# An encoder step with product-key experts: tokens in two groups, and the turns of the gate matrix spread among the second group's work

## The chip, the cores and the metric

The kernel runs on one core of a Trainium2 chip. The metric is device time in microseconds of one launch, the median of several runs. TensorE is called PE, VectorE DVE, ScalarE ACT, GpSimd POOL, and SyncE, whose queue sends most DMAs, SP.

## The reference

One layer on 640 tokens of width 1024: 512 of a prompt and 8 x 16 of running samples with 256 cached rows each. Everything is float32.

```python
h = rmsnorm(x); z = h @ w_in                  # q, k, v, forget logits | q latent, kv latent, rope key
fo = attention of 8 fox heads x 64            # causal mask and a bias from cumsum(log sigmoid(forget))
mo = attention of 8 mla heads                 # low-rank keys and values, rotary part, mask by chunks of 64
x = x + concat(fo, mo) @ w_o
h = rmsnorm(x)
q = (h @ w_pq) in 8 heads x 256, each normalised
s1, s2 = q[:128] @ keys0.T, q[128:] @ keys1.T           # 128 scores each
(v1, i1), (v2, i2) = top_k(s1, 16), top_k(s2, 16)
sv, si = top_k(all 256 sums v1 + v2, 16)                # 16 of 16384 experts per head and token
e = i1[si // 16] * 128 + i2[si % 16]; g = softmax(sv)
x = x + sum over k of gelu(peer_u[e_k] . h) * g_k * peer_v[e_k]
y = rmsnorm(x)                                # and the new keys, values, logits and latents are outputs
```

## The kernel before, in words

The 640 tokens are five tiles of 128: tiles 0 to 3 are the prompt's, tile 4 the samples'. Every stage handles all five tiles and ends before the next one starts.

1. *Projections* (L837 to L908): x is loaded, normalised and multiplied with `w_in`, then queries and keys are made.
2. *Attention*: a plan of 40 units (L353 to L357). A unit is one pair of heads with one tile of queries, of kind `mla` or `fox` (16 each, with 128 to 512 keys), or one sample (8, among the others). PE's loop (L996) issues in step n the scores of unit n (L914), the transposes of the probabilities of unit n - 2 (L955) and the products with the values of unit n - 3 (L966). DVE takes row maxima and normalises (L1256, L1265), ACT does exponentials and copies transposes. In a sample the values are 24 matmuls of 32 columns (L988) and 6 more (L993).
3. *Out projection and norm* (L1011, L1020 and DVE L1297 to L1304), one tile after the other; `w_o` (4 MB) was loaded during attention.
4. *Queries and scores* of the 8 heads (L1044 and L1051 queries, L1076 scores, L1080 squares), in the order `QUERY_ORDER`. Behind them DVE chooses (`head_pair`, L1314): for each half of a head the 16 best of 128 scores, with MAX8, FIND_INDEX8 and MATCH_REPLACE8, then for a pair of heads the 16 best of the candidate sums, and two one-hots (L1382). POOL decodes these into indices (`decode`, L560).
5. *Gate matrix*: the choices of the first three tiles (`TD = 3`, 384 tokens) are transposed (L1090 to L1094). Then come 48 turns of 8 tokens (L1413): DVE builds two one-hots per token (`bsel` L1417, `asel` L1420 and L1425), PE multiplies them (L1108), ACT copies the result out (`evict`, L781), and SP stores it to memory, 2 MB per four turns (L465).
6. *Dense loop*, 128 blocks: for the first three tiles all 128 x 128 experts are computed densely, weighted with the gate matrix (L1125, L1141 to L1143). Beside it DVE handles the other two tiles with rows that POOL gathers by index (L1449, L1469, L1473). Before the loop x is folded into PSUM (L1116).
7. The last norm and the stores of y.

The order within each engine's queue is the order of the code: the loops of PE, ACT, DVE, POOL and SP are written out separately and meet through semaphores. `later`, `turn_choices`, `norm` and the others named below under the change are new. The lines that set the wait into the dense loop are these:

```python
pe.wait_ge(g_copied, CHUNKS * CHUNK // 4)                      # L1112
pe.wait_ge(dense_open, 4)                                      # L1113, DVE's after the last store
pe.wait_ge(hl_ready, 1)
for b in range(2 * TD):
    mm(ps[:, b], ident[:], x2[...], ...).then_inc(x2_folded, 1)  # L1116
...
sp.wait_ge(x2_folded, 2 * TD)                                  # L475, then the gate matrix and v blocks are loaded
```

Of the kernel before, what the change touches and what calls it, by code (L numbers as in the profile page):

```python
# [6 lines left out]
F32 = mybir.dt.float32  # L29
F32R = mybir.dt.float32r  # L30
# [39 lines left out]
CHUNKS = NTD // CHUNK  # L70

QUERY_ORDER = [("queries", 0), ("scores", 0), ("queries", 1), ("scores", 1)] + [
    (step, h + n) for h in range(2, PH, 2) for step in ("queries", "scores") for n in range(2)]
PARTS = 4
PART = CHUNK // PARTS
LAST_ORDER = [*range(TD, T), *range(TD)]


def peer_step_kernel(nc, t_in, t_out):

    base, end = 16512, 229344

    class Region:


        def __init__(self, at):
            self.at = at

        def __call__(self, name, shape, dtype=F32):
            size = int(np.prod(shape[1:])) * {F32: 4, F32R: 4, U32: 4, BF16: 2}[dtype]  # L90
            t = nc.alloc_sbuf_tensor_at(name, shape, dtype, offset=self.at)
            self.at += (size + 31) // 32 * 32
            assert self.at <= end, (name, self.at)
            return t

    with ExitStack() as ctx:
# [4 lines left out]
        r = Region(base)  # L101
        ident = r("ident", [P, P])
        ones = r("ones", [P, P])
        small = r("small", [P, 64])
        eps_col = r("eps_col", [P, 8])
        stat = r("stat", [P, 2, 6])
        late_at = r.at

        c_rope = r("c_rope", [P, 2, NT])
        c_rrow = r("c_rrow", [P, 2, T, ROPE // 2])  # L110
        selh = r("selh", [P, FH, P], BF16)
        selb = r("selb", [P, DB, P])
        cb = r("cb", [P, 3 * P + DS], BF16)
        gm = r("gm", [P, KD])
        bfb = r("bfb", [P, T, FH])
        gq = r("gq", [P, QL])
        gkv = r("gkv", [P, KVL])
        fv = r("fv", [P, T, FH * HD])
        zt_at = r.at
        zT = r("zT", [P, T, 4, P])  # L120
        fqT = r("fqT", [P, 4, NT])
        kt_at = r.at
        kT = r("kT", [P, 4, NT])
        ncT = r("ncT", [P, SEQ])
        nc3 = r("nc3", [P, SEQ], BF16)
        nc_mid = r("nc_mid", [P, SEQ], BF16)
        w_uv = r("w_uv", [P, MH * VD])
        wu_at = r.at
        w_uq = r("w_uq", [P, 2, MH, P])
        w_uk = r("w_uk", [P, MH, NOPE])  # L130
        w_ukT = r("w_ukT", [P, MH, P])
        zr_at = r.at
        zr = r("zr", [P, T, RW])
        r2_at = r.at
        krl = r("krl", [P, T, P])
        cqn = r("cqn", [P, T, QL])
        ckvn = r("ckvn", [P, T, KVL])
        fk = r("fk", [P, T, FH * HD])
        a_at = r.at

        z = Region(zr_at)
        qps = z("qps", [P, DB, MH, DS])
        qrs = z("qrs", [P, DB, MH, DS])
        assert z.at <= r2_at

        a1 = Region(a_at)
        hT = a1("hT", [P, KD, NT])
        wv_at = a1.at
        rmsb = a1("rmsb", [P, NT])
        rstdb = a1("rstdb", [P, NT])  # L150
        wr_at = a1.at
        wr = a1("wr", [P, KD, RW])
        wk_at = a1.at
        wk = a1("wk", [P, KD, FH * HD])
        wv = Region(wv_at)("wv", [P, KD, FH * HD])
        assert wv_at + 4 * KD * FH * HD <= wk_at
        sq = Region(a1.at)("sq", [P, KD, NT])
        wk_hi = a1("wk_hi", [P, KD, FH * HD], F32R)
        wq_hi = Region(a1.at - 4 * KD * FH * HD)("wq_hi", [P, KD, FH * HD], F32R)
        wq_at = a1.at  # L160
        wq = a1("wq", [P, KD, FH * HD])
        wr_hi = Region(a1.at)("wr_hi", [P, KD, RW], F32R)
        wv_hi = a1("wv_hi", [P, KD, FH * HD], F32R)
        h_lo = Region(a_at)("h_lo", [P, KD, NT], F32R)
        wr_lo = Region(wr_at)("wr_lo", [P, KD, RW], F32R)
        wk_lo = Region(wk_at)("wk_lo", [P, KD, FH * HD], F32R)
        wv_lo = Region(wv_at)("wv_lo", [P, KD, FH * HD], F32R)
        wq_lo = Region(wq_at)("wq_lo", [P, KD, FH * HD], F32R)
        h_hi2 = [Region(at)(f"h_hi{n}", [P, KD // 2, NT], F32R) for n, at in enumerate((zt_at, kt_at))]
# [5 lines left out]
        a2 = Region(a_at)  # L175
        qmT = a2("qmT", [P, MH, NT])
        kmT = a2("kmT", [P, MH, SEQ])
        vm = a2("vm", [P, TP, MH * VD])
        prob = a2("prob", [P, 6, SEQ])
        probT = a2("probT", [P, 2, 2, SEQ])  # L180
        qbd = a2("qbd", [P, 4, DB, 2, DS])
        oT = a2("oT", [P, 8, NT])
        latT = a2("latT", [P, MH, P])

        s1 = Region(wu_at)
        vs = s1("vs", [P, 2, 2, FH * HD])
        ckTs = s1("ckTs", [P, 2, L])
        krTs = s1("krTs", [P, 2, L])
        assert s1.at <= zr_at
        s2 = Region(r2_at)  # L190
        kTs = s2("kTs", [P, 2, 4, L])
        vn = s2("vn", [P, 2, FH * HD])
        ckr = s2("ckr", [P, 2, 2, KVL])
        ckn = s2("ckn", [P, 2, KVL])
        lfs = s2("lfs", [P, L])
        ncS = s2("ncS", [P, L])
        assert s2.at <= a_at

        l1 = Region(late_at)
        x2 = l1("x2", [P, T, D])  # L200
        h2_at = l1.at
        h2 = l1("h2", [P, T, D])
        gfin = l1("gfin", [P, D])
        gate = l1("gate", [P, T, SEL])
        eidx = l1("eidx", [P, TG * SEL], U32)
        iota = l1("iota", [P, NK])
        gsum = l1("gsum", [P, 2, T * PH])
        ix = l1("ix", [P, PER, GROUP], U32)
        e_at = l1.at
        e1 = l1("e1", [P, T, SEL])  # L210
        e2 = l1("e2", [P, T, SEL])
        gap = l1("gap", [P, T, SEL])
        g_at = l1.at
        gffn = l1("gffn", [P, D])
        h2T = l1("h2T", [P, KD, NT])
        wpq = l1("wpq", [P, 2, KD, 2 * P])
        assert l1.at <= a_at
        l2 = Region(a_at)
        w_o = l2("w_o", [P, 8, D])
        assert l2.at <= a_at + 4 * MH * (NT + SEQ)  # L220
        top_at = end - 2 * 4 * KD * NTD
        hd = Region(top_at)
        hh = hd("hh", [P, KD, NTD], F32R)
        hl = hd("hl", [P, KD, NTD], F32R)

        l3 = Region(a_at)
        pq = l3("pq", [P, 2, 2, NT])
        pq2 = l3("pq2", [P, 2, 2, NT])
        keysT = l3("keysT", [P, 2 * PH, NK])
        scb = l3("scb", [P, 2, T, 2, NK])  # L230
        rt = l3("rt", [P, 2, 8])
        rs = l3("rs", [P, 2, 8])
        sr = l3("sr", [P, 2, T, 2, NK])
        cand_at = l3.at
        cand = l3("cand", [P, 2, T, CAND])
        candr = l3("candr", [P, 2, T, CAND])
        onehot = l3("onehot", [P, 2, T, TK, TK])
        onehot2 = Region(cand_at)("onehot2", [P, 2, T, TK, TK])
        assert TK * TK <= 2 * CAND
        v16 = l3("v16", [P, 2, T, 2, TK])  # L240
        i16 = l3("i16", [P, 2, T, 2, TK], U32)
        i16f = l3("i16f", [P, 2, T, 2, TK])
        cv = l3("cv", [P, 2, T, TK])
        ci = l3("ci", [P, 2, T, TK], U32)
        hi = l3("hi", [P, 2, T, TK], U32)
        lo = l3("lo", [P, 2, T, TK], U32)
        outer = l3("outer", [P, 2, T, TK], U32)
        assert l3.at <= top_at

        k9 = Region(g_at)  # L250
        i1T = k9("i1T", [P, NTD])
        i2T = k9("i2T", [P, NTD])
        gT = k9("gT", [P, NTD])
        bsel = k9("bsel", [P, PARTS, PART, NK])
        asel = k9("asel", [P, PARTS, PART, NK])
        stage = k9("stage", [P, 2, NK, CHUNK])
        assert k9.at <= top_at

        assert h2_at == late_at + 4 * T * D
        rows5 = Region(late_at)("gbuf", [P, 2, T * D])  # L260
        gbuf = rows5[:, :, 0:STEPS * NTD].rearrange("p a (c k t) -> p a c k t", c=CHUNKS, k=STEPS)
        assert TD * D >= STEPS * NTD
        z0 = Region(e_at)
        dots = z0("dots", [P, PER, GROUP])
        gelu = z0("gelu", [P, PER, GROUP])
        wts = z0("wts", [P, PER, GROUP])
        actv = z0("actv", [P, 2, NTD])
        assert z0.at <= g_at
        k10 = Region(g_at)
        vbuf = k10("vbuf", [P, PER, GROUP, D])  # L270
        v_at = k10.at
        vb = k10("vb", [P, PER, D])
        vl = Region(v_at)("vl", [P, PER, D], F32R)
        vh = k10("vh", [P, 2, D], F32R)
        ga = k10("ga", [P, 2, NTD])
        acth = k10("acth", [P, 2, NTD], F32R)
        actl = k10("actl", [P, 2, NTD], F32R)

# [66 lines left out]


        wait_carrier = sem("wait_carrier")

# [1233 lines left out]
```

## Time and profile before

| | us |
|---|---|
| median of 3 runs (lowest, highest) | 1989.03 (1985.73, 1989.65) |
| the profiled execution's own time | 1997.39 |
| its span, first to last instruction | 1995.6 |
| busy PE, DVE, ACT, POOL | 1816.5, 1557.1, 768.4, 906.7 |
| mean granted clock of PE | 0.94 |

The page of the profile divides the span into 40 slices of 50 us. Counted from 0, PE is busy at 8 tenths or more everywhere but in slices 0 and 13 to 18, DVE is at 5 tenths or below until slice 9 and at 8 or more from slice 12 on but for one, and the granted clock of PE, in tenths, is below 9 in slices 0, 4 to 7, 11 to 14 and 18. A granted clock of 1.00 is 2.4 GHz, 0.50 is 1.2 GHz. A busy share says only that an engine works; which engine bounds a stretch is read from the stretch itself.

### The profile page before, as it was taken

Reading aid. Unit: us, or ns where it says so; the run is one execution under the profiler, and the core shown is the slowest. Engines: PE = TensorE matmul, PEld = TensorE weight load, DVE = VectorE, ACT = ScalarE, POOL = GpSimd, SP = SyncE. Lnnn points to the kernel's source line nnn. Section 1 sums busy time; section 2 is a strip of 40 time slices with the busy share of each in tenths; the row PEclk is TensorE's granted clock in tenths of the full one; section 3 lists DMA queues with packets and bytes.
Section 4 is the critical chain, followed back from the end, with each engine's and each line's share of the span. In section 5 each row is a group of like instructions: output and inputs, shape, how many; then the busy total and the mean of one; then the engine's idle time right before and its main releaser. Section 6 shows DMA issues by size and latency. Waiting matters only on the chain.

```text
span 1995.6 us, 28371 instructions
## 1 busy us (share of the span) xinstructions
PE 1816.5 (91%) x9103; PEld 1479.4 (74%) x9103; DVE 1557.1 (78%) x3225; ACT 768.4 (39%) x1250; POOL 906.7 (45%) x731
## 2 busy tenths in 40 slices
PE   6999999999899607657999999999999999999998
PEld 4882566645566406655999999999999999999997
DVE  5305343322678889985999999999999999999999
ACT  4321543302111109982434443444344434443443
POOL 0003000000044441004777777777777777777772
PEclk8999887799988759998999999999999999999999
DMA  6110214021110005448999999999999999999994
GB/s 242 43 62 2 84 56 169 33 85 42 43 32 34 1 28 204 185 184 294 392 391 410 404 401 404 400 403 404 398 410 404 395 404 410 403 404 404 410 404 197
DMA packets 159308, 502.60 MB, mean 252 GB/s; under 512 B 17776, under 2 KB 51504, under 8 KB 155536
## 3 DMA queue, kind: packets, MB, share of 16 engines
q0 software_dynamic: 73728, 268.47, 34.2%
q1 hardware_dynamic: 85520, 233.42, 30.5%
q8 instruction: 27, 0.44, 0.1%
q14 instruction: 33, 0.27, 0.0%
HBM read 470.99 MB, written 30.84 MB: 251 GB/s over the span
## 4 chain that ended last, share of the span: by engine, by line
PE 82%; DVE 12%; ACT 2%; issue 2%; DMA 1%; SPq 0%; DVEq 0%; ACTq 0%
PE ps L1125 25%; PE ps L1141 9%; PE ps L1142 9%; PE ps L1143 9%; PE ps L1044 6%; DVE asel L1425 4%; PE ps L1020 3%; DVE bsel L1417 3%; PE ps L863 2%; PE ps L864 2%; PE ps L865 2%; PE ps L963 2%; PE ps L1051 1%; PE ps L988 1%; PE ps L977 1%
## 5 line engine op out<-in xcount | busy, mean ns | idle before, releaser
L552 POOL DMA_INDIRECT vbuf<-in_peer_v,ix x256 | 373.8, 1460 | 221.6 <-DMA gate_matrix<-stage 143.9
L552 POOL DMA_INDIRECT ubuf<-in_peer_u,ix x256 | 371.4, 1451 | 156.4 <-POOL ix L607 109.3
L1141 PE MATMUL ps<-hh,uh 128*128 128x384 f32 x1024 | 346.3, 338 | 10.5 <-DVE ul L1166 10.4
L1142 PE MATMUL ps<-hl,uh 128*128 128x384 f32 x1024 | 345.2, 337 | 0.0
L1143 PE MATMUL ps<-hh,ul 128*128 128x384 f32 x1024 | 344.9, 337 | 0.0
L1449 DVE SCALAR_TENSOR_TENSOR ubuf<-ubuf,h 128x1024 f32<-128x1024 f32 x256 | 302.8, 1221 | 1.1 <-issue 1.1
L1125 PE MATMUL ps<-vh,acth 128*128 128x512 f32 x774 | 240.9, 392 | 0.0
L1125 PE MATMUL ps<-vh,actl 128*128 128x512 f32 x774 | 239.8, 391 | 0.0
L1125 PE MATMUL ps<-vl,acth 128*128 128x512 f32 x774 | 239.7, 391 | 0.0
L1141 PEld LDWEIGHTS ps<-hh,uh 128*128 128x128 f32 x1024 | 193.2, 189 | 17.4 <-DVE ul L1166 12.4
L1142 PEld LDWEIGHTS ps<-hl,uh 128*128 128x128 f32 x1024 | 193.2, 189 | 5.0 <-issue 0.2
L809 ACT ACTIVATE vh<-vb 128x1024 fp32r<-128x1024 f32 x128 | 135.7, 1060 | 154.1 <-PE ps L1125 153.5
L1143 PEld LDWEIGHTS ps<-hh,ul 128*128 128x128 f32 x1024 | 193.2, 189 | 0.0
L1166 DVE TENSOR_TENSOR vl<-vb,vh 128x1024 fp32r<-128x1024 f32 x128 | 156.4, 1222 | 39.3 <-ACT vh L809 28.0
L574 POOL TENSOR_TENSOR onehot<-onehot,i16f 128x2560 f32<-128x2560 f32 x7 | 48.3, 6897 | 301.9 <-DVE onehot L1382 301.9
L1125 PEld LDWEIGHTS ps<-vl,acth 128*128 128x128 f32 x774 | 145.3, 188 | 32.8
L1125 PEld LDWEIGHTS ps<-vh,actl 128*128 128x128 f32 x774 | 145.2, 188 | 31.7
L1469 DVE SCALAR_TENSOR_TENSOR x<-vbuf,wts,x 128x1024 f32 x128 | 163.9, 1280 | 0.0
L1473 DVE SCALAR_TENSOR_TENSOR x<-vbuf,wts,x 128x1024 f32 x128 | 163.8, 1280 | 0.0
L1166 DVE TENSOR_TENSOR ul<-ub,uh 128x1024 fp32r<-128x1024 f32 x129 | 157.4, 1220 | 4.8 <-ACT uh L799 4.8
L1125 PEld LDWEIGHTS ps<-vh,acth 128*128 128x128 f32 x774 | 143.5, 188 | 21.7
L1108 PE MATMUL ps<-asel,bsel 128*128 128x128 f32 x768 | 100.4, 285 | 46.3 <-DVE asel L1425 46.3
(291 smaller groups left out, 2859.5 us busy)
## 6 DMA issues: line engine op xcount, KB each, us to landing
ub<-in_peer_uT SPq DMA_DIRECT2D x129, 512.0 KB
vb<-in_peer_v SPq DMA_DIRECT2D x128, 512.0 KB
gate_matrix<-stage SPq DMA_DIRECT2D x12, 2048.0 KB, 6.3
gbuf<-gate_matrix SPq DMA_DIRECT2D x64, 384.0 KB
wpq<-in_wpq SPq DMA_DIRECT2D x8, 1024.0 KB, 4.9
kTs<-in_past_k SPq DMA_DIRECT2D x8, 512.0 KB, 4.4
vs<-in_past_v SPq DMA_DIRECT2D x8, 512.0 KB, 4.9
w_o<-in_w_o SPq DMA_DIRECT2D x1, 4096.0 KB, 13.6
```

Of the source, the lines that this page charges most:

```text
L552: nc.gpsimd.indirect_dma_start(out=dst[:, slot, e, :], out_offset=None, in_=t_in[table], in_offset=bass.IndirectOffsetOnAxis(ix[:, slot, e ...
L809: A(vh[:, s % 2], vb[:, s], ACT.Copy).then_inc(vh_ready, 1)
L1044: mm(ps[:, c], wpq[:, h % 2, k, c * P:(c + 1) * P], h2T[:, k, 0:SEQ], start=(k == 0), stop=(k == KD - 1))
L1108: last = mm(ps[:, g, k * P:(k + 1) * P], bsel[:, q, tok], asel[:, q, tok], start=True, stop=True)
L1125: ins = mm(ps[:, 2 * d + half], a[:, d * P:(d + 1) * P], v[:, half * 512:(half + 1) * 512], start=False, stop=last_block and n == 2, skip_ ...
L1141: mm(ps[:, 6 + slot, 0:NTD], uh[:, slot, k], hh[:, k], start=(k == 0), stop=False)
L1142: mm(ps[:, 6 + slot, 0:NTD], uh[:, slot, k], hl[:, k], start=False, stop=False)
L1143: last = mm(ps[:, 6 + slot, 0:NTD], ul[:, s, k], hh[:, k], start=False, stop=(k == KD - 1))
L1166: V.tensor_tensor(low, full, high.bitcast(F32), ALU.subtract).then_inc(done, 1)
L1449: ins = V.scalar_tensor_tensor(out=ubuf[:, s, e], in0=ubuf[:, s, e], scalar=1.0, in1=row(h2), op0=ALU.mult, op1=ALU.mult, accum_out=dots[: ...
L1469: V.scalar_tensor_tensor(out=row(x2), in0=vbuf[:, s, 0], scalar=wts[:, s, 0:1], in1=row(x2), op0=ALU.mult, op1=ALU.add).then_inc(half_done, 1)
L1473: V.scalar_tensor_tensor(out=row(x2), in0=vbuf[:, s, 1], scalar=wts[:, s, 1:2], in1=row(x2), op0=ALU.mult, op1=ALU.add).then_inc(acc_done, 1)
```

## The change: what it does

The tokens are handled in two groups: X, tiles 0 to 2, those that the dense loop takes, and Y, tiles 3 and 4. X goes through attention, out projection, queries, scores and choices first. Then Y's attention follows (4 mla units of tile 3, then 4 fox units and the 8 samples), then Y's out projection, queries, scores and choices. X's gate matrix is made in between: 13 of its 48 turns beside the last 12 attention units, 10 beside Y's out projection and first queries, and three behind each of Y's 8 heads, with one left for the end; so four turns stand behind the last head's own choices. X's last pair of heads is chosen piecewise, 20 steps ahead of each of the 4 mla units.

With this go other addresses for most tiles (a table `AT` in place of the stacked regions), a second loading of `w_o`, `keysT` and the 8 `wpq` for Y, two buffers in place of four for a turn, double banks for queries and scores, and the stores of the gate matrix on ACT's queue. The dense loop has the same instructions. The core of the diff (the projections, the gather and dense loops and the end are the same but for names):

```diff
-        for m in range(32):
-            plan.append(("mla" if m < 16 else "fox", m % 16 // 4, (3, 0, 2, 1)[m % 4]))
-            plan += [("sample", b, 0) for b in range(DB) if 5 + 7 * b // 2 == m + 1]
+TILES = [(0, 1, 2), (3, 4)]
+PLAN = [(kind, c, i) for kind in ("mla", "fox") for c in range(4) for i in (2, 0, 1)]
+FIRST = len(PLAN)
+PLAN += [("mla", c, 3) for c in range(4)]
+FOX_AGAIN = len(PLAN)
+for c in range(4):
+    PLAN += [("fox", c, 3), ("sample", 2 * c, 0), ("sample", 2 * c + 1, 0)]
+GATES_FROM = FOX_AGAIN + 2
+IN_SLOTS = ALL + 3 - GATES_FROM
+IN_STEP = 20
...
+        def later():
+            turn = IN_SLOTS
+            behind = {("start", 0): 3, ("out", 3): 1, ("out", 4): 1, ("normed", 3): 1, ("normed", 4): 1, ("queries", 0): 1,
+                      ("scores", 0): 1, ("queries", 1): 1}
+            stages = [("start", 0), ("up", 0), ("out", 3), ("out", 4), ("normed", 3), ("normed", 4),
+                      ("queries", 0), ("scores", 0), ("queries", 1), ("scores", 1)]
+            for h in range(PH):
+                stages.append(("half", h))
+                if h + 2 < PH:
+                    stages += [("queries", h + 2), ("scores", h + 2)]
+                behind[stages[-1]] = 3
+                if h % 2 == 1:
+                    stages.append(("pair", h // 2))
+            behind["pair", PH // 2 - 1] = TURNS
+            for stage_ in stages:
+                yield stage_
+                for _ in range(min(behind.get(stage_, 0), TURNS + 1 - turn)):
+                    yield "gates", turn
+                    turn += 1
...
+            # SP
+            sp.wait_ge(pv_done, ALL)
+            load_out_weights(1)
+            load_rows(1)
+            load_query_weights(1, 0)
...
+            # PE
+            def turn_choices():
+                pe.wait_ge(topk_done, 1)
+                pe.wait_ge(decoded, PH)
...
+            for n in range(FIRST, ALL + 3):
+                if n < ALL:
+                    scores(n)
+                if n == FOX_AGAIN:
+                    turn_choices()
+                if FIRST + 2 <= n < ALL + 2:
+                    transpose_probabilities(n - 2)
+                if n > GATES_FROM:
+                    sum_gates(n - GATES_FROM - 1)
+                if n >= FIRST + 3:
+                    values(n - 3)
+            for stage_, x in later():
+                if stage_ == "gates":
+                    sum_gates(x - 1)
...
-            pe.wait_ge(g_copied, CHUNKS * CHUNK // 4)
-            pe.wait_ge(dense_open, 4)
-            pe.wait_ge(hl_ready, 1)
             for b in range(2 * TD):
                 mm(ps[:, b], ident[:], ...).then_inc(x2_folded, 1)
+            pe.wait_ge(g_copied, 2 * TURNS)
+            pe.wait_ge(dense_open, 4)
+            pe.wait_ge(hl_ready, 1)
...
+            # DVE
+            def make_gates(k):
+                if k >= 2:
+                    dve.wait_ge(sel_used, 2 * k - 2)
...
+            for n_ in range(FIRST, ALL + 4):
+                if n_ < FOX_AGAIN:
+                    for _ in range(IN_STEP):
+                        next(remaining, None)
+                if n_ == FOX_AGAIN:
+                    for _ in remaining:
+                        pass
+                    dve.sem_inc(gap_ready, 1)
+                    gate_values(0)
+                if n_ < ALL:
+                    row_max(n_)
+                if FIRST + 1 <= n_ <= ALL:
+                    normalise(n_ - 1)
+                k = n_ - GATES_FROM
+                if 0 <= k < IN_SLOTS:
+                    make_gates(k)
+                if n_ >= FIRST + 4:
+                    copy_out(n_ - 4)
```

PE, ACT and DVE each walk through `later()` in the same order and do their own part of each stage; a turn's sum on PE (`sum_gates`) comes one place behind its making on DVE.

## Rows read from the trace of the kernel before

**Rows 1.** Stretches: length, busy us (x instructions) of each engine, granted clock, DMA share, GB/s.

```profile
207.00:393.00 186.00, 180.95 (x1104) 120.96 (x1102) 77.37 (x233) 76.66 (x213) 4.96 (x24) 0.79 0.25 83
...
466.00:675.00 209.00, 190.79 (x800) 122.74 (x800) 145.57 (x774) 33.64 (x47) 53.52 (x25) 0.90 0.10 36
675.00:748.00 73.00, 12.89 (x57) 12.11 (x58) 64.42 (x275) 7.09 (x13) 42.06 (x26) 0.51 0.06 17
748.00:890.00 142.00, 98.54 (x761) 89.63 (x760) 140.04 (x375) 128.46 (x189) 5.75 (x5) 0.99 0.45 187
...
927.00:1980.00 1053.00, 1052.92 (x5323) 957.54 (x5324) 1019.02 (x1400) 441.76 (x667) 770.15 (x620) 1.00 1.00 394
```

**Rows 2.** Timeline, last gate turn: start, us, engine line, operation.

```profile
884.57 2.05 PE L1108 MATMUL ps<-asel,bsel 128*128 128x128 f32 x16 [0.96 <-DVE asel L1425]
884.93 1.23 DVE L1417 TENSOR_TENSOR bsel<-iota,i2T 128x1024 f32<-128x1024 f32 x1
```

**Rows 3.** Timeline of DVE, the last two heads' choices.

```profile
676.61 0.19 DVE L1344 RECIPROCAL rs<-rt 128x5 f32<-128x5 f32 x1 [3.09 <-ACT rt L760]
...
702.66 0.56 DVE L1353 TENSOR_TENSOR v<-v,rs 128x160 f32<-128x160 f32 x2
...
723.49 2.82 DVE L1382 TENSOR_TENSOR onehot<-hi,iota 128x2560 f32<-128x2560 uint32 x1
```

**Rows 4.** Chain that ended last: one head's queries, scores, squares.

```profile
598.65 13.97 PE ps L1044 x32
...
616.20 2.23 PE ps L1076 x20
618.43 2.14 PE ps L1080 x20
```

**Rows 5.** Chain in the attention: scores, transposes, values; a sample's scores and values.

```profile
220.60 1.91 PE ps L928 x4
...
223.54 0.59 PE ps L947 x8
...
226.12 0.58 PE ps L963 x4
...
228.15 0.88 PE ps L963 x8
...
231.76 1.02 PE ps L977 x16
...
234.06 3.38 PE ps L988 x24
237.45 1.05 PE ps L993 x6
```

**Rows 6.** Timeline: out projection of a tile; norm of the last tile.

```profile
450.88 13.90 PE L1020 MATMUL ps<-w_o,oT 128*128 128x512 f32 x32
...
464.82 1.22 DVE L1297 TENSOR_TENSOR x<-x,ps 128x1024 f32<-128x1024 f32 x1 [10.27 <-PE ps L1020]
...
467.87 1.29 DVE L1304 SCALAR_TENSOR_TENSOR h<-x,small,gffn 128x1024 f32<-128x1024 f32 x1
```

**Rows 7.** Timeline of POOL, one decode of five tiles, its first and last operation.

```profile
571.02 5.61 POOL L574 TENSOR_TENSOR onehot<-onehot,i16f 128x2560 f32<-128x2560 f32 x1
...
582.55 0.60 POOL L578 TENSOR_TENSOR e<-onehot 128x80 f32 x2 [0.25 <-POOL onehot L576]
```

**Rows 8.** Two stretches at the first sample's values (columns of Rows 1).

```profile
236.00:238.00 2.00, 2.00 (x14) 1.74 (x13) 0.00 (x0) 0.00 (x0) 0.00 (x0) 1.00 0.00 0
246.00:248.00 2.00, 2.00 (x4) 0.81 (x3) 0.69 (x1) 0.21 (x1) 0.00 (x0) 0.50 0.00 0
```

**Rows 9.** DMA issues: KB each, median us to landing.

```profile
w_o<-in_w_o SPq DMA_DIRECT2D x1, 4096.0 KB, 13.6
```

**Rows 10.** Timeline into the dense loop: the fold, the second block's first matmul.

```profile
901.38 6.91 PE L1116 MATMUL ps<-x,ident 128*128 128x512 f32 x12 [11.74 <-issue]
...
926.94 0.69 PE L1141 MATMUL ps<-hh,uh 128*128 128x384 f32 x1 [10.37 <-DVE ul L1166]
```

More of the change, by code:

```diff
@@ L160, in peer_step_kernel @@
[L160 to L169, printed above, removed]
+        ident = tile("ident", [P, P])
@@ L212, in peer_step_kernel @@
[L212 to L226, printed above, removed]
@@ new lines, in peer_step_kernel @@
+        asel = tile("asel", [P, 2, PART, NK])
+        stage = [tile(f"stage{k}", [P, NK, CHUNK]) for k in range(2)]
+        x2s, gates = GR[1].x2, GR[1].gate
+        gbuf = tile("gbuf", [P, 2, CHUNKS, STEPS, CHUNK])
+        ubuf = [tile(f"ubuf{s}", [P, GROUP, D]) for s in range(PER)]
+        vbuf = [tile(f"vbuf{s}", [P, GROUP, D]) for s in range(PER)]
+        ub = [tile(f"ub{s}", [P, KD, P]) for s in range(PER)]
+        ul = [tile(f"ul{s}", [P, KD, P], F32R, at=f"ub{s}") for s in range(PER)]
@@ L726, in _ @@
+            for n_ in range(FIRST + 2):
+                if n_ < FIRST:
                     exponentials(n_)
@@ new lines, in queries @@
+            def queries(g, h):
+                x, out = GR[g], query_bank(g, h)
+                pe.wait_ge(wpq_loaded[h % 2], 16 * (PH // 2 * g + h // 2 + 1))
+                if h == 0:
+                    pe.wait_ge(h2t_copied, 2 * (TILES[g][-1] + 1))
+                    pe.wait_ge(x2_ready, TILES[g][-1] + 1)
+                if h >= 2:
+                    pe.wait_ge(pq_copied, PH * g + h - 1)
+                for c in range(2):
+                    for k in range(KD):
+                        last = mm(out[:, c], x.wpq[h % 2][:, k, c * P:(c + 1) * P], x.h2T[:, k, :],
+                                  start=(k == 0), stop=(k == KD - 1))
+                last.then_inc(pq_done, 1)
@@ new lines, in _ @@
+            for stage_, x in later():
+                if stage_ == "gates":
+                    sum_gates(x - 1)
+                elif stage_ == "up":
+                    pe.wait_ge(o_copied, 8 + ALL - FIRST)
+                    for h in range(MH):
+                        last = mm(ps[64 * (h % 2):64 * (h % 2) + 64, 0, (h // 2) * P:(h // 2 + 1) * P],
+                                  w_uv[:, h * VD:(h + 1) * VD], latT[:, h], start=True, stop=True)
+                    last.then_inc(up_done, 1)
+                elif stage_ == "out":
+                    project_out(x)
+                elif stage_ == "normed":
+                    transpose_h2(x)
+                elif stage_ == "queries":
+                    queries(1, x)
+                elif stage_ == "scores":
+                    key_scores(1, x)
```

1332 lines of the change are left out of this document (705 added, 627 removed), and 8 rows, old and new, of the table AT.

## The prediction

> **What bounds the kernel now.** I read the stretches of the span first [rows 1]. From 927 us on, the dense loop runs with PE busy 1052.9 of 1053 us at a granted clock of 1.00; the change leaves its instructions as they are, so it stays at 1053. What can move is the 681 us between 207 (end of the projections) and 888 (end of the last gate turn). There the bound changes hands. Attention is PE's (181 of 186 us busy, granted clock 0.79), and so are the heads' queries and scores (191 of 209 us). Then PE has nothing to do for a tail of 73 us, in which DVE alone finishes the last two heads, and the gate matrix is DVE's (140 of 142 us). The idea that the trace invites is to lay DVE's 73 + 142 us beside PE's 186 + 209. The question is how much of that survives the waits between the two.
>
> **The prices.** One gate turn is 142/48 = 3.0 us of DVE; its 16 PE records take 2.05 us [rows 2]. One head's choices over five token tiles take 13.0 us (676.61 to 702.66 is two of them), the pair's part 23.7 us (702.66 until the second one-hot's 2.82 us end) [rows 3]; they go with the tiles, so for three tiles 7.9 and 15.0, for two 5.3 and 10.7 (an estimate: scaled, plus about 1 us for small operations that don't shrink). One head on PE: 13.97 us for 512 columns, 2.23 for scores, 2.14 for squares [rows 4]; for three tiles 10.5 + 1.3 + 1.3 = 13.1, for two 7.0 + 0.9 + 0.9 = 8.8. An attention unit with 512 keys at full clock: 1.91 scores, 0.88 transposes, 1.02 values [rows 5], and the others by their keys. A sample: 2.6 scores (223.54 to 226.12), 0.7 transposes, and 3.38 + 1.05 values [rows 5], 7.6 in all.
>
> **The stages of the changed kernel, one after the other.**
>
> *To 207 us:* the same instructions with other addresses. Nothing, at most a us either way, as the layouts alone differ.
>
> *Attention of the first three tiles, 24 units.* Their keys per triple are 384 + 128 + 256 = 1.5 times 512, so PE has 1.5 x (1.91 + 0.88 + 1.02) = 5.7 us for three units, a little over 46 for all. At the 0.79 of [rows 1] that is 59; no sample disturbs here, but ACT and DVE have about as much per unit, so I keep it. With 10 us of start and drain the stage ends at 277 (270 to 295).
>
> *Out projection:* 3 x 13.9 us [rows 6] and two sets of transposes of a good us each, 44; then the last tile's norm, 4.3 us from the start of the addition to h2 (464.82 to 469.16) [rows 6], and its transposes and copies, about 2. Before, the next queries covered it; now nothing does. To 327 or 328, say 327.
>
> *Eight heads of three tiles:* 8 x 13.1 = 105, two uncovered copies of about 2 us, by the 0.90 that this stage has [rows 1]: 121, to 448. DVE's three pairs (3 x 30.8 = 92 us) follow behind the scores and end at about the same time. PE bounds it.
>
> *The last pair among four units of 512 keys:* DVE has 30.8 us and three units' maxima and normalisation, some 8 us: the one-hots stand at 486. **Here a new wait appears.** PE's turn of the choices waits for POOL to decode both one-hots of this pair; one decode of five tiles took 12.1 us (571.02 to 583.15) [rows 7], of three about 7.5, so two end near 500. Behind that wait stand, on PE, the scores of the next unit and all that follows, and DVE behind these. With the turn and its copies: 503.
>
> *Twelve units with twelve gate turns on PE.* Four fox units of about 3.6 us and eight samples, less what was already done and plus the transposes and values still in flight, 78; 12 turns of about 1.9, 23; together 101 at full clock. DVE has under 6 us per step here, so PE bounds it, and its clock decides. In 207 to 393 the clock was 0.79 although PE was never idle [rows 1]: 42% of 186 us, or 78 us, at the lower level (1.2 GHz), and there were eight samples, so 9.8 us for each. The windows around the first show it: 1.00 while its 24 small matmuls run, 0.50 eight us after they ended, with PE busy 2.00 of 2.00 us in both [rows 8]. Here two samples in a row follow one fox unit: per triple 24.5 us of work, two lower stretches that each cost 4.9: 34.3, a factor of 1.40. 101 x 1.4 = 141, to 644.
>
> The Trainium skill (TensorE: Matmul & The Clock Gate, "What's actually happening") has the clock follow how busy PE has been. Read plainly, a PE with no gaps keeps 2.4 GHz and this stage takes the 101 us; the rows above, with PE full and the clock down, speak against it.
>
> *The second group's out projection.* SP sends for w_o again only when the last values are done: 13.6 us for 4 MB [rows 9]. Three turns (9 us) cover part. Then two projections of 13.9 with a turn between, the norm of 4.3, turns, the low part of h, and first queries, where turn k on DVE waits for turn k-2 on PE and that stands behind queries on PE. In order: w_o at +15, first projection to +30, second to +46, norm +50, two turns and the low part +60, first queries to +67, two heads' scores and the turns between to +84. To 728.
>
> *Eight heads of two tiles with three turns each.* On PE queries, the copy, scores and the owed turn take 7.0 + 1.4 + 1.8 + 2.0 = 12.2; only then may DVE make its second and third turn. With the next sums 16.5, and 1.5 for lower clock after PE's gaps: 18. Where a pair's choices come in, DVE has 10.7 + 5.3 + 9 = 25. Four stages of 18, three of 25, a last one of 14, the last pair 10.7 and one turn 3: 174 to 176. The last gate turn ends at **904**, against 888 before.
>
> *Into the dense loop.* Before, 38.9 us pass from the last turn (it starts at 884.93 [rows 2] and takes its 3.0, so 888.0) to the second block's matmuls (926.94), with the fold of x, 6.9 us, between the store and the loads [rows 10]. Now the fold runs beside the store: 32. The first ub load, the exponentials, eidx and the eight u gathers, all early before, come now in that gap, beside the store and the vb load; I cost them at nothing, and at up to 10 if the DMAs collide. A second loading of wpq and keysT hides under heads; the stores' change from SP's queue to ACT's costs an issue per 2 MB.
>
> **The sum.** +16 at the gates, -7 behind them: **+9 us** on the profiled 1997.4 (span 1995.6 and 1.8 around it). That run lay 8.4 over the median of 1989.0, so I say **1998**.
>
> **The rivals.**
> 1. *PE keeps its clock among the samples* because the gate sums between them fill its array (faster). For: in the gate stage PE was busy 98.5 of 142 us and had 0.99 [rows 1]. Against: the samples' 9.8 us each. It decides below a factor of about 1.3: at 1.0 the stage takes 101, 40 less: 1958. This is also what the skill's rule would give. Chance 0.22.
> 2. *The queues fit better:* the two-tile heads take only DVE's own 8 x 5.3 + 4 x 10.7 + 25 x 3 = 160, the projection 76, the three-tile heads 112: 16 + 8 + 9 less, 1965. For: turns can run ahead by two. Against: turn k waits behind queries, eight times. Chance 0.14.
> 3. *PE falls to the lower clock in the two-tile heads* since it is idle some 7 us beside each pair: queries of 14 instead of 7 in the four short stages and sums of 4: about 40 more, 2038. For: 0.51 in the tail [rows 1], when PE idled. Against: the 0.99 of the gate stage. Chance 0.15.
>
> My forecast has the remaining 0.49. A measurement of this kernel can tell about 0.2%, 4 us, from no change; the forecast's own range, 1985 to 2020, holds some of that: 0.12 of its 0.49 lies within, 0.37 above. So faster 0.22 + 0.14 = 0.36, same 0.12, slower 0.37 + 0.15 = 0.52. Faster and slower both hold much, so the range is wide: 1955 (rival 1) to 2040 (rival 3).
>
> **What would show it.** PE waiting some 10 us for POOL's second decode, where the choices are turned; granted clock near 0.7 among the twelve units (1.0 and 100 us: rival 1); DVE waiting for gate sums in the head stages, 18 and 25 us alternating; PE idle some 4 us for w_o; a gap of about 32 us before the second block. If the dense loop is longer than 1053 us, or the first 207 us change, the reasoning is wrong.

## The result and the profile after

The changed kernel takes 2011.75 us (median of 4 runs, 2011.1 to 2022.97) against 1989.18 beside it: a ratio of 1.0131, with a 95% interval of 1.0093 to 1.0168. It is 22.6 us slower. The profiled execution took 2011.1 us, its span is 2008.9: 13.3 more than the span of 1995.6 before.

The stretches of its span, cut where its stages end; columns as in [rows 1].

```profile
206.00:266.00 60.00, 54.18 (x433) 36.17 (x434) 38.83 (x128) 40.73 (x124) 0.00 (x0) 0.97 0.26 106
266.00:314.00 48.00, 44.11 (x120) 20.58 (x119) 11.71 (x15) 3.79 (x9) 0.00 (x0) 1.00 0.07 24
314.00:422.00 108.00, 104.01 (x430) 68.73 (x431) 78.97 (x453) 20.30 (x37) 31.65 (x24) 0.98 0.23 79
422.00:481.00 59.00, 21.88 (x78) 10.83 (x77) 55.60 (x214) 12.25 (x30) 33.61 (x30) 0.68 0.15 47
481.00:610.00 129.00, 128.29 (x795) 99.34 (x794) 65.89 (x192) 57.37 (x119) 4.58 (x18) 0.79 0.33 111
610.00:668.00 58.00, 48.15 (x205) 30.74 (x205) 29.87 (x62) 21.52 (x32) 0.00 (x0) 0.90 0.39 153
668.00:882.00 214.00, 135.51 (x838) 123.39 (x836) 184.37 (x680) 88.48 (x148) 43.18 (x42) 0.84 0.28 108
882.00:930.00 48.00, 21.09 (x71) 16.26 (x72) 13.09 (x21) 10.72 (x12) 18.35 (x20) 0.68 0.92 356
930.00:1992.00 1062.00, 1062.00 (x5316) 962.27 (x5316) 1021.63 (x1397) 447.13 (x665) 796.98 (x620) 1.00 1.00 390
```

The first group's attention (206 to 266), out projection (to 314), heads (to 422) and last pair (to 481), the twelve units with turns (to 610), the second group's projection (to 668) and heads (to 882), the way into the dense loop, and the loop. In the first group's attention, without samples, the clock is 0.97 and in its heads 0.98, where [rows 1] had 0.79 and 0.90; among the samples it is 0.79, as it was. DVE has 184 of 214 us in the second group's heads, more than any other engine.

The chain of waits from the last turn to the second block, start, us, what:

```profile
875.57 3.28 DVE bsel L1510
...
882.08 3.77 PE ps L1163 x16
...
886.94 7.86 DMA gate_matrix<-stage
...
901.09 5.76 SPq L505
...
907.05 17.76 DMA vb<-in_peer_v
...
929.70 0.69 PE ps L1242
```

The last turn's DVE work ends at 882.5, at 888.0 before [rows 2]: 5.5 us earlier. From there to the second block's first matmul 47.2 us pass, 38.9 before (926.94 [rows 10] less 888.0): 8.3 more. From that matmul to the last of the loop and of the values behind it 1071.0 us pass, 1059.9 before: 11.1 more. The tail is 0.6 shorter. Together 13.3.

Is the profiled execution of before a fair base for the 5.5? Three kernels below leave everything ahead of the dense loop as it was before. In them the first out projection began at 387.6, 388.0 and 386.3, not at 393.3, and the last turn ended at 878.3, 878.7 and 873.8, not at 888.0. One of them, the first; columns as above:

```profile
207.00:387.00 180.00, 175.08 (x1108) 119.16 (x1106) 77.07 (x233) 76.90 (x213) 4.97 (x24) 0.82 0.26 86
```

The attention that [rows 1] shows in 186 us at 0.79 takes 180 here at 0.82, and the heads, from the first queries to the last scores, 210.7 us instead of 214.8. So the profiled execution of before, 8.4 us over its median, spent the excess ahead of the gates. Against the mean of the three (876.9) the last turn of the changed kernel ends 5.6 us later; its gap is 7.5 us longer than theirs (39.7). 5.6 + 7.5 + 11.1 - 0.6 is 23.6, close to the 22.6 of the medians.

### The profile page after: what moved, and what is told of

Its sections match the earlier page's. It is cut to its first block, busy times and chain, and to the rows that moved or that the text cites. A ratio compares the mean times of both kernels' runs of the same rounds, so it can differ in the third digit from the quotient of the medians.

```text
span 2008.9 us, 28008 instructions
## 1 busy us (share of the span) xinstructions
PE 1812.3 (90%) x9103; PEld 1501.9 (75%) x9103; DVE 1586.6 (79%) x3299; ACT 772.0 (38%) x1277; POOL 950.0 (47%) x779
## 4 chain that ended last, share of the span: by engine, by line
PE 81%; DVE 13%; DMA 2%; ACT 2%; issue 1%; POOL 1%; SPq 1%; DVEq 0%; ACTq 0%; POOLq 0%
PE ps L1226 26%; PE ps L1242 9%; PE ps L1243 9%; PE ps L1244 9%; PE ps L1119 4%; PE ps L1163 4%; PE ps L1094 4%; PE ps L944 2%; PE ps L945 2%; PE ps L946 2%; PE ps L1075 1%; PE ps L1051 1%; DVE bsel L1510 1%; DVE asel L1517 1%; DMA vb<-in_peer_v 1%
## 5 line engine op out<-in xcount | busy, mean ns | idle before, releaser
L628 POOL DMA_INDIRECT ubuf<-in_peer_u,ix x256 | 381.0, 1488 | 156.2 <-POOL ix L653 109.1
L628 POOL DMA_INDIRECT vbuf<-in_peer_v,ix x256 | 393.0, 1535 | 78.0 <-issue 78.0
L1242 PE MATMUL ps<-hh,uh 128*128 128x384 f32 x1024 | 349.4, 341 | 26.8 <-DVE ul L1266 19.7
L1612 DVE SCALAR_TENSOR_TENSOR ubuf<-ubuf,h2Y 128x1024 f32<-128x1024 f32 x256 | 302.8, 1221 | 1.1 <-issue 1.1
L1163 PE MATMUL ps<-asel,bsel 128*128 128x128 f32 x768 | 116.3, 315 | 76.6 <-DVE asel L1517 55.6
L1163 PEld LDWEIGHTS ps<-asel,bsel 128*128 128x128 f32 x768 | 110.1, 227 | 82.4 <-issue 81.9
L1632 DVE SCALAR_TENSOR_TENSOR x2Y<-vbuf,wts,x2Y 128x1024 f32 x128 | 163.8, 1280 | 0.0
L1636 DVE SCALAR_TENSOR_TENSOR x2Y<-vbuf,wts,x2Y 128x1024 f32 x128 | 163.8, 1280 | 0.0
```

The costliest lines, as they stand in the source:

```text
L628: nc.gpsimd.indirect_dma_start(out=dst[slot][:, e, :], out_offset=None, in_=t_in[table], in_offset=bass.IndirectOffsetOnAxis(ix[:, slot, e ...
L1163: last = mm(ps[:, 6 + half, j * P:(j + 1) * P], bsel[:, k % 2, tok], asel[:, k % 2, tok], start=True, stop=True)
L1242: mm(ps[:, 6 + slot, 0:NTD], uh[slot][:, k], hh[:, k], start=(k == 0), stop=False)
L1612: ins = V.scalar_tensor_tensor(out=ubuf[s][:, e], in0=ubuf[s][:, e], scalar=1.0, in1=row(h2Y), op0=ALU.mult, op1=ALU.mult, accum_out=dots[ ...
L1632: V.scalar_tensor_tensor(out=row(x2s), in0=vbuf[s][:, 0], scalar=wts[:, s, 0:1], in1=row(x2s), op0=ALU.mult, op1=ALU.add).then_inc(half_do ...
L1636: V.scalar_tensor_tensor(out=row(x2s), in0=vbuf[s][:, 1], scalar=wts[:, s, 1:2], in1=row(x2s), op0=ALU.mult, op1=ALU.add).then_inc(acc_don ...
```

## The experiments

The median of the kernel before, measured anew beside each group of runs, lies between 1988.7 and 1990.8. A few us between two medians therefore say little; where the 95% intervals of two ratios overlap, what follows rests on the traces. The ratio of the changed kernel is 1.0131 (1.0093 to 1.0168).

### What lengthens the dense loop

The loop's instructions are the same, PE is full in both kernels, the clock is 1.00. The 18 matmuls of a block's values in the chain of waits, start and us, first of the kernel before, then of the changed one:

```profile
1307.17 4.12 PE ps L1125 x18
...
1315.46 4.12 PE ps L1125 x18
```

```profile
1305.27 4.18 PE ps L1226 x18
...
1313.67 4.18 PE ps L1226 x18
...
1322.06 4.18 PE ps L1226 x18
...
1330.43 4.16 PE ps L1226 x18
...
1338.79 4.18 PE ps L1226 x18
...
1347.19 4.18 PE ps L1226 x18
```

A block takes 8.29 us before. After, it takes 8.40, 8.39, 8.37, 8.36 and then 8.40 again, and so through the whole loop: a pattern that repeats to the hundredth, with the four buffers of ul and vl. That points to something that stands fixed, such as where the tiles lie, and not to transfers that come and go. Three kernels made from the one before, run once each, test that; what is compared is the loop in the trace, at a clock of 1.00 in all of them. The first moves two tiles:

```diff
-        hd = Region(top_at)
+        hd = Region(top_at - 224)
```

> The kernel before, with the two halves of the dense input (hh, hl) 224 bytes lower, so that their addresses leave the same remainder by 512 as in the changed kernel; nothing else is touched. Theory A: the dense loop of the changed kernel is 10.9 us longer (second block's first matmul to last matmul: 1062.6 against 1051.7 us) because of where its tiles lie; PE is 100.00 us busy of 100 in both, with 503 matmuls in the changed kernel and 508 here. If it is the place of hh and hl, the 24 matmuls of a block that read them go from 4.16 us towards the 4.21 us of the changed kernel, while the 18 others stay at 4.12: the loop gets 4 to 6 us longer. Theory B: the longer loop comes from something else (other tiles' places, the transfers, the order of instructions): the loop stays at 1051.7 within 0.5 us.

(The 1051.7 and 1062.6 of this text and the next count to the last matmul that reads hh, 8.2 us short of the 1059.9 and 1071.0 used elsewhere.)

```profile
1307.27 4.08 PE ps L1125 x18
...
1315.59 4.08 PE ps L1125 x18
```

The block takes 8.32 us: 4.24 for the 24 matmuls with hh and hl, and 4.08, not 4.12, for the 18 others, whose operands stayed where they were. The loop takes 1062.7, 2.8 more, less than the 4 to 6 of theory A. Places matter, but the two kinds are not independent: what one loses the other partly gets back.

```diff
+        k10.at += 64
         vh = k10("vh", [P, 2, D], F32R)
+        k10.at += 448
...
+        k10.at += 128
         actl = k10("actl", [P, 2, NTD], F32R)
...
+        k10.at += 448
         uh = k10("uh", [P, 2, KD, P], F32R)
```

> The kernel before, with hh and hl left in place and the dense loop's other operands moved by 64 to 512 bytes, so that vh, acth, actl and uh leave the remainders by 512 that they have in the changed kernel (384, 320, 448, 256 instead of 320 for all). Theory A, if it is these tiles: the 18 matmuls of a block that take vh, vl, acth and actl go from 4.12 us towards 4.18 and the 24 others from 4.16 towards 4.21, the loop from 1051.7 towards 1062: 5 to 11 us longer. If only the place of hh and hl matters, or theory B holds (not the addresses): 1051.7 within 0.5 us.

```profile
1302.19 4.17 PE ps L1129 x18
...
1310.58 4.17 PE ps L1129 x18
```

8.39 us a block, 4.22 and 4.17; the loop takes 1071.5. Pads of 64 to 448 bytes in the kernel before give it the whole loss of the changed kernel. A third place for hh and hl:

```diff
-        hd = Region(top_at)
+        hd = Region(top_at - 160)
```

> The kernel before, with hh and hl 160 bytes lower, so that every operand of the dense loop leaves the same remainder (320) by 512. With hh and hl at 480 a block takes 4.17 us for its 24 matmuls with hh or hl and 4.12 for the 18 others (mean of start to start over the loop); at 256 it took 4.24 and 4.08. If the distance between the remainders of the two operands of a matmul is what counts, distance 0 should be as regular as the 18 others are, where all are at 320 (227 ns a matmul): 4.15 to 4.17 and 4.08 to 4.12. If only odd multiples of 32 are good (hh at 480 against 320 lies 160 away, at 256 it lies 64 away), 4.20 to 4.24.

```profile
1301.83 4.12 PE ps L1125 x18
...
1310.14 4.12 PE ps L1125 x18
```

8.31 us, 4.19 and 4.12: the first part lies between the two answers that the text allowed, so neither of its two rules, the distance between the remainders or odd multiples of 32, is shown. The other way round, in the changed kernel, 22 tiles move (the text says 21) so that every operand of the loop has the remainder by 512 of the kernel before. Entries of the table, gathered from its lines:

```diff
-    "hh": 30976, "x2Y": 43264, "hl": 59648, "uh0": 80128, "uh1": 84224, "vh": 165248, "actl": 197056, "ub3": 224704,
+    "hh": 31200, "x2Y": 43488, "hl": 60384, "uh0": 81216, "uh1": 85312, "vh": 165184, "actl": 196928, "ub3": 225088,
...
```

> The changed kernel with 21 tiles at other addresses, 64 to 1088 bytes away, so that each operand of the dense loop leaves the remainder by 512 that it has in the kernel before (uh, ul, vh, vl, acth, actl 320; hh, hl 480); the absolute addresses and their order stay those of the changed kernel. In the kernel before, moving operands by 64 to 512 bytes lengthened the loop from 1059.9 to 1071.5 us (first matmul of the second block to the last matmul's end), the 1071.0 of the changed kernel. Theory A: the remainders decide; then a block takes 8.29 us again instead of 8.38, the loop 1059 to 1061, and the whole is 10 to 12 us shorter. Theory B: it is the absolute place or the order of the tiles: the loop stays at 1069 to 1072.

```profile
1302.49 4.12 PE ps L1226 x18
...
1310.77 4.12 PE ps L1226 x18
```

8.29 us again, 4.17 and 4.12, and the loop takes 1059.0. The kernel takes 2000.67 us, 11.1 less than the changed one (1.006 of before, 1.0033 to 1.0088). Theory A is shown for these two layouts: with the same places within 512 bytes the loop takes the same time, though the tiles lie elsewhere in memory. Whether a smaller step than 512 would do, and what in PE's reading of its operands makes it so, was not tried and stays open.

### What the turns cost in the second group's heads

DVE and POOL in the changed kernel, timeline around 742 us: start, us, engine, line, operation, operands.

```profile
742.57 2.34 POOL L588 TENSOR_TENSOR onehotY<-onehotY,i16fY 128x1024 f32<-128x1024 f32 x1
742.59 3.40 DVE L1510 TENSOR_TENSOR bsel<-iota,i2T 128x1024 f32<-128x1024 f32 x1
744.98 3.45 POOL L591 TENSOR_TENSOR onehotY<-onehotY 128x512 f32<-128x512 f32 x3
745.91 1.47 DVE L1512 TENSOR_TENSOR asel<-iota,i1T 128x256 f32<-128x256 f32 x1
747.30 2.30 DVE L1517 TENSOR_SCALAR asel<-iota,i1T,gT 128x128 f32<-128x128 f32 x6
...
749.52 1.21 DVE L1510 TENSOR_TENSOR bsel<-iota,i2T 128x1024 f32<-128x1024 f32 x1
```

The bsel at 742.59 starts 0.02 us behind a product of POOL's decode and takes 3.40 us; the next one, at 749.52, has POOL idle and takes 1.21. 3.40 is the 2.32 that POOL still needs and about one bsel. The small asel behind it takes 1.47 instead of the 0.43 of the last turn before, the six single ones 2.30 instead of 1.64. The Trainium skill (SBUF — State Buffer, "Who interferes with whom") says that a DVE instruction with two inputs in SBUF contends with a GpSimd instruction that reads SBUF, and calls the ports that they share an exclusive lock. The trace agrees, by these 3.40 against 1.21 us. In the whole changed kernel the four bsel beside a decode took 3.39 us on average, the 44 others 1.22. TENSOR_SCALAR was held up too: four products of the normalisation beside a decode took 2.4 us on average, 12 others 0.49. The top-16 searches kept their 0.28 us beside the same decodes.

```diff
-                behind[stages[-1]] = 3
+                behind[stages[-1]] = (3, 6, 0, 6, 0, 6, 0, 4)[h]
```

> The changed kernel with the turns behind the second group's heads dealt out otherwise: 3, 6, 0, 6, 0, 6, 0, 4 instead of three behind each head, so that no turn stands where POOL decodes a pair. In the changed kernel four turns stood there, and in each bsel took 3.39 us instead of 1.22, the two-token asel 1.47 instead of 0.42, and the six single ones 2.0 instead of 1.6 together: 15.6 us of DVE over the four, in a stage where DVE is 95 to 98 percent busy. Theory: DVE and POOL hinder each other there, DVE bounds the stage, so the last turn ends 11 to 15 us earlier (at 868 to 871 us instead of 882.4) and the whole gets as much shorter. Rival 1: the bunched turns wait for PE's sums, which stand behind queries; then the gain is given back, -3 to +6 us. Rival 2: POOL's decode slows whatever DVE does beside it (the candidate search of the next head); then nothing changes, within 3 us, and other groups of DVE show longer means.

The gate operations of that stretch (668 to 890), grouped: count, busy us, mean ns, idle time before. First of this kernel, then of the changed one:

```profile
L1510 DVE TENSOR_TENSOR bsel<-iota,i2T 128x1024 f32<-128x1024 f32 x29 | 35.4, 1222 | 19.1 <-PE ps L1163 18.9
L1512 DVE TENSOR_TENSOR asel<-iota,i1T 128x256 f32<-128x256 f32 x29 | 12.2, 420 | 0.0
```

```profile
L1510 DVE TENSOR_TENSOR bsel<-iota,i2T 128x1024 f32<-128x1024 f32 x29 | 44.1, 1520 | 26.6 <-PE ps L1163 26.3
L1512 DVE TENSOR_TENSOR asel<-iota,i1T 128x256 f32<-128x256 f32 x29 | 16.3, 562 | 0.0
```

The bsel is at 1222 ns throughout; no group of DVE's searches got longer, so rival 2 falls. DVE's idle time before bsel, waiting for PE's sums, went from 26.6 to 19.1 us, so rival 1 falls too: bunched turns wait less, not more. The second block begins at 906.5 instead of 929.7, 23.2 earlier. Of these, 15.6 are what POOL's decode had held up (four turns of about 7.0 us instead of 3.1) and 7.5 are those waits; about 2 are given back, since the last pair's own product on DVE now meets POOL's decode (3.25 us instead of 1.21). The edit does one thing more: the last turn no longer stands behind the last pair, so its sums, copy and store, until 894.8 in the changed kernel, no longer end the chain. From the pair's one-hots (start of L1486) to DVE's first step behind the store (acth, L1597) 21.8 us pass in the changed kernel and 11.3 here, which gives some 5.5 beside the turn itself. This part was not tried by itself. And 3.7 are lost ahead of it all, as this execution's first choices of the second group began at 687.7, not at 684.0. The kernel takes 1984.97 us, 26.8 less than the changed one and 0.9975 (0.9956 to 0.9994) of before. My 11 to 15 had only the first part.

### What lengthens the way into the loop

```diff
-            for s in range(PER):
-                for e in range(GROUP):
-                    gather(ubuf, "peer_u", s, e, u_loaded)
+            for e in range(GROUP):
+                gather(ubuf, "peer_u", 0, e, u_loaded)
...
             for s in range(PER):
+                if s == 1:
+                    pool.wait_ge(vb_loaded[0], 16)
+                for e in range(GROUP):
+                    if s >= 1:
+                        gather(ubuf, "peer_u", s, e, u_loaded)
                 for e in range(GROUP):
                     gather(vbuf, "peer_v", s, e, v_loaded)
```

> The changed kernel with the first row gathers in another order: only the two for the first block are issued at once; those of the next three blocks (6 for u, 6 for v, 512 KB each) wait until the first vb has landed. In the changed kernel the last turn's end to the second block's first matmul took 47.3 us, before 38.9; the first vb landed 17.76 us after its issue (before: 8.83), and SP's issue of ub took 5.76 us. Theory: the eight gathers for u, done long before in the kernel before, now share the DMA engines (about 400 GB/s, so 4 MB are some 10 us) with the store, gbuf, ub and vb. Then with 3 MB of them and 3 MB of v out of the way vb lands 9 to 13 us earlier, and the stretch of 47.3 us falls to 34 to 39. Rival 1: the delay is in the queue's issues, not in bytes: under 3 us. Rival 2: the held gathers are late for the second to fourth block; then a wait of DVE for u or v of 3 to 8 us appears behind them and half the gain is given back.

Its chain, start, us, what:

```profile
905.49 1.10 SPq L505
...
906.80 7.85 DMA vb<-in_peer_v
...
919.54 0.69 PE ps L1246
```

SP's issue of ub takes 1.10 us instead of 5.76, vb lands after 7.85 instead of 17.76, and the gap falls from 47.2 to 34.9. 1999.97 us, 11.8 less than the changed kernel (1.0066 of before, 1.0041 to 1.0091). The theory stands: the row gathers in flight made the loads late. No wait for the held rows of more than 1.3 us appeared behind it.

### Two smaller waits

```diff
+            sp.wait_ge(s_done, 2 * ALL)
+            load_out_weight(0)
+            load_rows(1)
+            sp.wait_ge(pv_done, ALL - 2)
+            load_out_weight(1)
             sp.wait_ge(pv_done, ALL)
-            load_out_weights(1)
-            load_rows(1)
+            load_out_weight(2)
+            load_out_weight(3)
```

> The changed kernel with half of the second loading of the out projection's weights, and the second group's rows of x, sent for when the last sample's scores (and the last other unit's values) are done instead of after the last values. In the changed kernel the load ends the chain there for 11.28 us (612.26 to 623.5). Theory: the transfer of 4 MB sets the projection's start, 13.6 us for all of it; with 2 MB of it sent some 20 us ahead the wait falls by 5 to 7 us, and the second projection starts that much earlier. Since turns of the gate matrix fill DVE meanwhile and the rest of the group is a chain, the whole gets 4 to 7 us shorter. Rival: DVE's turns, of which a fixed number must be made by the end, bound that stretch; then the gain reappears as DVE's idle time before the first queries' choices is shorter but its turns wait longer: under 2 us.

2008.18 us, 3.6 less (1.0085, 1.0053 to 1.0116): a little under the forecast, and not clear of the changed kernel's interval. The chain shows what became of the wait:

```profile
615.79 1.17 DVE bsel L1518
...
619.09 2.05 PE ps L1171 x16
621.14 1.02 PE ps L1208 x16
622.16 13.93 PE ps L1102 x32
```

The load no longer ends it. A turn on DVE, its sums on PE and the samples' own up-projection now hold the first projection until 622.16, 10.2 us behind the last values (612.0); in the changed kernel it was 13.9 (609.7 to 623.6).

```diff
+TURN_AT = FOX_AGAIN + 1
...
-                if n == FOX_AGAIN:
+                if n == TURN_AT:
                     turn_choices()
```

> The changed kernel with the first group's choices turned by PE one attention unit later; the first gate turn stays where it was. In the changed kernel PE waited 10.07 us for POOL's decode (until 480.75) with the next unit's scores queued behind, and DVE then 8.36 us for PE. Theory: with a sample's scores ahead of that wait, DVE, ACT and PE have a unit to work on meanwhile, and the twelve units end 4 to 8 us earlier; so does the whole. Rival: POOL's decode holds up DVE beside it (two products of the normalisation took 4.19 and 5.21 us there, 0.88 elsewhere for the pair), so the unit that is let in only waits on DVE: under 2 us.

2005.54 us, 6.2 less (1.0092, 1.0065 to 1.0119); these intervals overlap too, but the trace shows the last sample's values ending 8.0 us earlier. PE's wait for POOL fell from 10.1 to 4.1 us. The twelve units, from the choices' turn to the last sample's values, columns as in [rows 1], first of the changed kernel, then of this one:

```profile
480.74:609.69 128.95, 128.24 (x794) 99.30 (x794) 65.64 (x190) 57.37 (x119) 4.58 (x18) 0.79 0.33 110
```

```profile
481.04:601.70 120.66, 119.95 (x755) 93.25 (x755) 63.38 (x184) 55.05 (x114) 4.39 (x18) 0.81 0.33 112
```

### All five together

> The changed kernel with the five edits together: turns dealt out 3, 6, 0, 6, 0, 6, 0, 4; first gathers of the second to fourth block held until the first vb has landed; the dense loop's operands at the places by 512 of the kernel before; half of the second loading of the out projection's weights early; choices turned one unit later. Alone they gave 26.8, 11.8, 11.1, 3.6 and 6.2 us against the changed kernel's 2011.75. Theory: they lie in stretches that follow one another (units, projection, heads, the way into the dense loop, the loop), each at the end of a chain, so they add up: 59 us less, 1952 (1948 to 1958), 1.7 to 2.1 percent under the kernel before. Rival: earlier units and weights only let the second group's heads wait longer for DVE, and the last pair's decode on POOL, which now ends the chain after the last turn, hides what the held gathers gave: then 10 to 15 us of it are lost, 1962 to 1967.

1963.54 us, 0.9873 of before (0.9856 to 0.989), 48.2 less than the changed kernel and not 59: the rival's figure, though not by its mechanism. The way into the loop kept its gain (41.5 us from the last turn to the second block, 54.1 with the turns dealt out alone), and the last turn ends at 850.0, 2.4 us ahead of that kernel. The loop lost 2 (1061.0). What else is missing is in the units:

```profile
483.86:613.08 129.22, 128.52 (x755) 99.26 (x755) 63.58 (x184) 55.88 (x114) 4.38 (x18) 0.75 0.38 129
```

They take 129.2 us again, with PE full in all of it but 0.7 and the clock at 0.75. Two more kernels take one edit out each, the early weights or the later turning:

> The kernel with the five edits, less the early half of the out projection's weights. With all five it took 1963.5 us, 10 to 11 more than the edits' sum: its twelve units with turns took 129.2 us (483.9 to 613.1) as in the changed kernel (129.0), not the 120.7 of the run with the choices turned later alone. PE was full in all three, and the granted clock there was about 0.75, against 0.80 in that run. Theory A: the early weights stand in the way of the samples' loads and take back what the later turning gave; without them the units take 120 to 123 us, and the whole 1957 to 1961. Theory B: the clock falls with the exact order in which the small matmuls of samples and the gate sums meet, whatever the weights do; the units stay at 127 to 131, the early weights' 3 to 4 us are lost: 1965 to 1968.

```profile
483.56:604.23 120.67, 119.96 (x755) 93.21 (x755) 63.39 (x184) 55.02 (x114) 4.39 (x18) 0.81 0.33 112
```

> The kernel with the five edits, less the later turning of the choices. If the later turning was worth nothing in that company (its units took 129.2 us, as many as without it), this runs at 1962 to 1966 like the five together, with units of 127 to 131 us and PE's wait of some 10 us for POOL's decode back in front of them. If it was worth its 6 us and something else took them, this is 5 to 7 us slower: 1968 to 1971.

```profile
484.30:610.58 126.28, 125.58 (x794) 96.35 (x794) 65.44 (x190) 57.59 (x119) 4.58 (x18) 0.81 0.39 137
```

Without the early weights the units take 120.67 us, as with the later turning alone, and the kernel **1957.58 us, 0.985 of before (0.980 to 0.990)**: the lowest median here, 31.6 us under before. Without the later turning they take 126.3, and the kernel 1960.50 (0.9859, 0.9807 to 0.9912), less than either answer of that text. The intervals of the three kernels overlap, so their order is not shown.

The first of the two gives theory A's numbers. That the early weights took back what the later turning gave is not shown by them. PE did not wait for samples: it was idle for 0.7 us in all five of these stretches. Time by clock gives 128.95 x 0.79 = 102 and 126.28 x 0.81 = 102 us of work with the early turning, 120.66 x 0.81 = 98 and 129.22 x 0.75 = 97 with the later. The work adds up; what differs is how much of it fell at the lower of PE's two levels, 1.2 GHz. That share differs between executions without any such edit: the first attention of the kernel before and of its three copies with moved tiles has the same instructions and took 186 us at 0.79 to 179 at 0.83. Each kernel was profiled once, and one of the four executions without the early weights took 1965.39 us at a mean clock of 0.946, where the others had 1956.47 to 1958.1 at 0.951 and 0.952. So the 8.5 us may belong to the weights or to the execution; that stays open.

## Why the prediction was right, and where not

Slower was the likeliest sign, and 2011.75 lies in the range of 1955 to 2040, 13.75 above the forecast of 1998. The sum was +16 at the gates, -7 behind them and nothing in the loop. Against the three other fronts it is +5.6, +7.5 and +11.1. The sign came out for other reasons than I gave, and that the total came near is luck: on the profiled execution the last turn ended 21.5 us before its forecast 904, while the way into the loop and the loop took 15.2 and 11.1 us more than theirs.

**"The change leaves its instructions as they are, so it stays at 1053."** This step failed, by 11.1 us, half of the whole. I had costed other addresses at nothing because the instructions were the same, and had named no bound for them. The pads and the moved tiles show that the addresses alone do it. The text did say what would prove it wrong: a loop longer than 1053 us.

**"I cost them at nothing, and at up to 10 if the DMAs collide."** They collided: 47.2 us against the forecast 32, where holding the gathers gives 34.9. The nothing in the sum failed, and even the upper end of 10 was 5 short. The gathers move 4 MB, w_o is 4 MB in 13.6 us [rows 9], and the fold that used to stand between store and loads had been taken out of the way.

**The first group's stages** were costed 22 us too dear: choices turned at 480.7, forecast 503. The attention ended at 265.8, not 277: I kept the 0.79 of [rows 1] for units with no sample among them, while the same text laid that 0.79 to the samples; the clock there was 0.97. The out projection took 48.6 us (50 forecast). The heads took 108 us, not 121, at 0.98; PE bounded them, 104.01 of 108 us busy, as I had it. Behind them DVE, 55.60 of 59 us busy, gave back 4 us. The wait for POOL's second decode is where it was forecast, with 10.1 us.

**The twelve units:** 101 us at full clock was the forecast, 102 was measured, but at 0.79 and not at 1/1.40 = 0.71: 129 us instead of 141. Rival 1 falls: PE was busy 128.24 of 128.95 us, and the clock was at 0.79. The reading of the Trainium skill (TensorE: Matmul & The Clock Gate, "What's actually happening") by which a PE without gaps keeps its clock falls with it.

**The second out projection** went as written: weights at 13.9 us behind the last values (15 forecast), the third head's queries at +81.5 (84).

**The second group's heads:** 176 us forecast, 191 measured (691.2 to 882.5). The 15 us between the two are about the 15.6 us in which DVE stood behind POOL's decode, which I had not seen could happen. It was in the profile of before, in the tail of the heads:

```profile
723.76 7.98 POOL L574 TENSOR_TENSOR onehot<-onehot,i16f 128x2560 f32<-128x2560 f32 x1 [26.24 <-DVE onehot L1382]
726.46 7.97 DVE L1393 TENSOR_TENSOR onehot<-onehot,i16f 128x2560 f32<-128x2560 f32 x1
```

Two products of the same size, DVE's begun while POOL's ran; 7.97 us where the one-hot of that size took 2.82 [rows 3]. That row would have put turns and decodes apart on paper. With them apart the kernel goes towards rival 2 (queues that fit better): from the third head's queries to the end of the last one-hots, with all turns made, 167.9 us pass (694.8 to 862.6), between its 160 and the forecast's 176. Rival 3 had PE at a lower clock in these heads; it was 0.84 over them, but DVE set the pace.

## What to carry to other kernels

A new memory layout is an edit of its own: time a steady loop before and after it, compare one period to the hundredth, and keep operands of a matmul loop at the places within 512 bytes that were good. Before putting vector work beside another queue, look in a trace for DVE products that take longer beside POOL's than elsewhere, and deal the two out apart. Edits that each gain by themselves need not add: what counts is measured with all of them in. And where PE's clock changes within a stretch, one profiled execution of each kernel does not tell an edit's few us from those of the execution.

## What the runs showed that was not expected

- 224 bytes' difference in the place of two tiles made the 24 matmuls that read them 0.07 us slower and 18 others, which do not read them, 0.04 us faster.
- A product on DVE took 3.40 us instead of 1.21 when it came 0.02 us behind one on POOL.
- With PE full, the same 97 to 98 us of work took 120.7 or 129.2 us, at a granted clock of 0.81 or 0.75, in two kernels that differ in when 2 MB of weights were sent for. Whether that is the reason was not shown.
